# Layer norms of a decoder layer: where the channel sums are made, where their results are kept, and when the weights behind them are loaded

### Which function is being tuned?

```python
u = x * (1 + sc1) + sh1
m, ... = mixer(u, ...)            # ends with concat(y_conv, y_ssm) @ w_out, 2048 -> 1024 channels
x = layer_norm(ALPHA * x + (1 + g1) * m, ln1_g, ln1_b)
v = x * (1 + sc2) + sh2
hid = jnp.square(jax.nn.relu(jnp.einsum('bld,df->blf', v, w_up)))      # 1024 -> 4096
x = layer_norm(ALPHA * x + (1 + g2) * jnp.einsum('blf,fd->bld', hid, w_down), ln2_g, ln2_b)
```

### Which lines change?

1. **Sums on GpSimd.** GpSimd adds the 8 float32 blocks of a tile into `lsum` as they are evicted (`ln_sum`, 7 adds). TensorE multiplies ones with that one block: one float32 matmul where there were eight. For the last half tile it takes `lsum` of seven blocks and the eighth by itself (`split=True`). `ln_adds` is gone.
2. **Sum and 1/std stay in PSUM.** ScalarE makes the mean's square straight from bank 6, VectorE the variance (one instruction instead of three), and ScalarE writes Exp into bank 7. Per block VectorE then subtracts the mean from x in place (step `c`, reads bank 6) and multiplies with 1/std into `lt1` (step `s`, reads bank 7): 16 steps in the order `NORM`, spread over the next tile's evictions (`NORM_D`, `NORM_DN`). TensorE may start a tile's `ln_stats` only when the steps of the tile before it are all done.
3. **Samples in one bank.** The samples' 8 units go side by side into one bank and are evicted by one pair of instructions; their sum over blocks is a reduction on VectorE, their norm four instructions over all blocks. Their statistics in the first norm move behind the last tile.
4. **w_out blocks in U.** Two more w_out blocks lie in `U`, which the mixer is done with, and no longer in x's place. x of tile 1536 is loaded in one piece, without a wait on TensorE.
5. **w_up loads between sums.** GpSimd issues MLP blocks 0 and 1 after two of tile 1536's seven adds, block 2 after two more, the rest after the last.

The core of the diff:

```diff
-                (1, 1): (w3(U[:, 14336:16384]), d_u, 1), (2, 0): (w3(r2b(6144, 2048)), d_wo[0], 1), (2, 1): (w3(r2b(7168, 2048)), d_wo[1], 1),
+                (1, 1): (w3(U[:, 14336:16384]), d_u, 1), (2, 0): (w3(U[:, 10240:12288]), d_wo[0], 1), (2, 1): (w3(U[:, 12288:14336]), d_wo[1], 1),
...
+        NORM = [("c", 0), ("c", 1), ("c", 2), ("s", 0), ("c", 3), ("s", 1), ("c", 4), ("s", 2), ("c", 5), ("s", 3), ("c", 6), ("s", 4), ("c", 7), ("s", 5), ("s", 6), ("s", 7)]
+        NORM_DN = {2: NORM[0:3], 3: NORM[3:6], 4: NORM[6:8], 5: NORM[8:11], 6: NORM[11:14], 7: NORM[14:16]}
...
-            def ln_stats(L, p, order):
+            def ln_stats(L, p, order, split=False):
                 t0, n = order[p]
-                pe.wait_ge(*(v_res, 120 + 8 * (p + 1)) if L is LN[1] else (L["v_x"], 8 * (p + 1)))
                 if p >= 1:
-                    pe.wait_ge(L["v_stat"], 4 * (p - 1) + 3)
-                mm(pe, pb[6][:, 0:n], [(ones, X1(kk, t0, n)) for kk in range(8)]).then_inc(L["p_mean"], 1)
+                    pe.wait_ge(L["v_ln"], ln0(order, p))
...
+                else:
+                    pe.wait_ge(L["l_sum"], sum0(order, p) + 7)
+                    pe.matmul(pb[6][:, 0:n], lhsT=ones, rhs=lsum[:, 0:n], start=True, stop=True).then_inc(L["p_mean"], 1)
+                    pe.wait_ge(L["a_lsq"], unit0(order, p) + 8)
+                mm(pe, pb[7][:, 0:n], [(onesb[:], sqS[:, kk, :] if n == NS else sqt2[:, kk, 0:n]) for kk in range(8)]).then_inc(L["p_msq"], 1)
...
             def ln_rstd(L, p, order):
                 n = order[p][1]
-                act.wait_ge(L["v_stat"], 4 * p + 3)
...
+                A(lvar[:, 0:n], pb[6][:, 0:n], AF.Square, scale=2.0 ** -10).then_inc(L["a_rstd"], 1)
+                act.wait_ge(L["v_stat"], p + 1)
+                A(lvar[:, 0:n], lvar[:, 0:n], AF.Ln, bias=LN_EPS).then_inc(L["a_rstd"], 1)
+                act.wait_ge(L["a_rstd"], 3 * p + 2)
+                A(pb[7][:, 0:n], lvar[:, 0:n], AF.Exp, scale=-0.5).then_inc(L["a_rstd"], 1)
...
+            def ln_norm(L, p, order, step):
                 t0, n = order[p]
...
+                if what == "c":
+                    stt(X, pb[6][:, 0:n], -(2.0 ** -10), X).then_inc(L["v_ln"], 1)
+                else:
...
+                    tt(lt1[kk % 4][:, 0:n], X, pb[7][:, 0:n], ALU.mult).then_inc(L["v_ln"], 1)
...
-            pool.wait_ge(p_st, 32)
-            pool.wait_ge(v_tA, 32)
-            pool.wait_ge(l_dec, 16)
-            pool.dma_start(out=r2b(6144, 2048), in_=w_out_d[2]).then_inc(d_wo[0], 16)
-            pool.dma_start(out=r2b(7168, 2048), in_=w_out_d[6]).then_inc(d_wo[1], 16)
+            pool.dma_start(out=U[:, 10240:12288], in_=w_out_d[2]).then_inc(d_wo[0], 16)
+            pool.dma_start(out=U[:, 12288:14336], in_=w_out_d[6]).then_inc(d_wo[1], 16)
...
-            for i in range(4):
-                if i >= 2:
-                    sp.wait_ge(mm_o, 38)
-                sp.dma_start(out=R2[:, 4096 + i * 1024:5120 + i * 1024], in_=x_d[3][:, i * 1024:(i + 1) * 1024]).then_inc(d_xin[3] if i < 2 else d_x3, 16)
+            sp.dma_start(out=R2[:, 4096:8192], in_=x_d[3]).then_inc(d_xin[3], 16)
```

More of the change, by code:

```diff
@@ new lines, in ln_stats, with out_pairs @@
+                mm(pe, pb[7][:, 0:n], [(onesb[:], sqS[:, kk, :] if n == NS else sqt2[:, kk, 0:n]) for kk in range(8)]).then_inc(L["p_msq"], 1)
+            def out_pairs(kd, t0, n):
+                cb, cc = divmod(kd, 2)
+                return [(OUTB[cb, h][0][:, kk, cc * 128:(cc + 1) * 128], ymix[:, h * 8 + kk, t0:t0 + n]) for h in range(2) for kk in range(8)]
+            for p, (t0, n) in enumerate(ORDER1):
+                if n == NS:
+                    g = unit0(ORDER1, p)
+                    pe.wait_ge(s_dve, 10)
+                    pe.wait_ge(g_dve, 8)
+                    pe.wait_ge(LN[0]["v_x"], g - 5)
+                    for kd in range(8):
+                        last = mm(pe, bank_o(g)[:, kd * NS:(kd + 1) * NS], out_pairs(kd, t0, n))
+                    last.then_inc(mm_o, 1)
+                    ln_stats(LN[0], p - 1, ORDER1)
+                    continue
@@ new lines, in ln_norm @@
+            def ln_norm(L, p, order, step):
+                t0, n = order[p]
+                what, kk = step
+                X = X1(kk, t0, n)
+                if what == "c":
+                    stt(X, pb[6][:, 0:n], -(2.0 ** -10), X).then_inc(L["v_ln"], 1)
+                else:
+                    dve.wait_ge(L["v_ln"], ln0(order, p) + NORM.index(("c", kk)) + 1)
+                    if kk == 0:
+                        dve.wait_ge(L["a_rstd"], 3 * p + 3)
+                    done = sum(0 if m == NS else 8 for _, m in order[:p]) + kk - 3
+                    if done >= 1:
+                        dve.wait_ge(L["a_ln"], done * (2 if L is LN[0] else 1))
+                    tt(lt1[kk % 4][:, 0:n], X, pb[7][:, 0:n], ALU.mult).then_inc(L["v_ln"], 1)
@@ L1226, in dve_program, with sum_samples @@
+            def sum_samples(L):
+                dve.tensor_reduce(out=lsumS, in_=Xt[4].rearrange("p k t -> p t k"), axis=AX.X, op=ALU.add).then_inc(L["v_sum"], 1)
             L = LN[0]
+            bk = lambda b: b[:, 0:128].rearrange("p (k j) -> p k j", j=NS)
             for p, (t0, n) in enumerate(ORDER1):
+                g = unit0(ORDER1, p)
+                if n == NS:
+                    dve.wait_ge(mm_o, g + 1)
+                    tt(Xt[4], bk(bank_o(g)), mod[:, 16:24, 1:17], ALU.mult).then_inc(v_xs, 1)
+                    dve.wait_ge(v_xs, 1)
+                    tt(Xt[4], Xt[4], xs[:], ALU.add).then_inc(L["v_x"], 1)
+                    dve.wait_ge(L["v_x"], g + 1)
+                    sum_samples(L)
+                    ln_moments(L, p - 1, ORDER1)
+                    continue
@@ L1252, in dve_program @@
-            dve.wait_ge(L["a_ln"], 56)
+                        for step in NORM_D.get(kd, ()):
+                            ln_norm(L, p - 1, ORDER1, step)
+                    if p == 4:
+                        for step in NORM_D.get(kd + 1, ()):
+                            ln_norm(L, 2, ORDER1, step)
+            ln_moments(L, 3, ORDER1)
+            ln_samples(L, 3, ORDER1, V_L1G, V_L1B)
+            dve.wait_ge(L["v_ln"], ln0(ORDER1, 4))
             tt(dts[:], Xt[4], mod[:, 32:40, 1:17], ALU.mult).then_inc(L["v_sv"], 8)
```

304 lines of the change are left out of this document (168 added, 136 removed).

### What does the profiler show before the change?

The page is one execution under the profiler, slowest core; times in us unless marked ns, Lnnn a source line. Parts: engine busy times, 40 slices in busy tenths (PEclk is TensorE's granted clock), DMA queues, the critical chain, the costliest instruction groups (busy, mean ns, idle before and its releaser), DMA issues.

```text
span 1340.1 us, 21639 instructions; the slowest of 8 cores (1328.8 to 1340.1 us)
## 1 busy us (share of the span) xinstructions
PE 1142.6 (85%) x7249; PEld 567.9 (42%) x7249; DVE 784.2 (59%) x1060; ACT 537.5 (40%) x865; POOL 347.2 (26%) x379
## 2 busy tenths in 40 slices
PE   0089979749999998897999768999999999999973
PEld 0034434215555544443344323444444444444452
DVE  1089968796888898884144523444344444434785
ACT  0077854215666666662145414401310320133454
POOL 1121142224556554551033312100000000000354
PEclk9999979869999999998999878999999999998987
DMA  9990056962766722128300060331221221210113
GB/s 228 222 173 8 1 120 188 289 226 47 104 108 101 116 43 52 37 48 202 117 1 1 1 110 1 45 51 33 35 45 33 39 41 32 47 34 3 63 64 125
DMA packets 32969, 108.29 MB, mean 81 GB/s; under 512 B 4080, under 2 KB 6768, under 8 KB 31584
## 3 DMA queue, kind: packets, MB, share of 16 engines
q0 software_dynamic: 17792, 45.56, 23.1%
q1 hardware_dynamic: 12768, 52.99, 12.1%
q10 hardware_dynamic: 2304, 8.39, 1.6%
HBM read 126.26 MB, written 26.21 MB: 114 GB/s over the span
## 4 chain that ended last, share of the span: by engine, by line
PE 52%; DVE 20%; DMA 9%; issue 9%; ACT 6%; POOL 1%; DVEq 0%; ACTq 0%; POOLq 0%; SPq 0%
PE PS L42 51%; DVE s_R L901 10%; DVE s_R L893 7%; ACT s_R L599 5%; DMA s_WR<-w_ada 5%; DMA s_WR<-w_out 3%; DMA nss<-s_R 1%; POOL s_U L1436 1%; DVE s_U L893 1%; DMA s_R<-sts 1%; DVE s_R L1016 1%; DVE s_U L898 1%; PE PS L446 1%; DMA s_WR<-w_up 1%; ACT s_U L599 0%
## 5 line engine op out<-in xcount | busy, mean ns | idle before, releaser
L42 PE MATMUL PS<-s_R,s_WR 128*128 128x512 bf16 (+2 forms) x3024 | 545.6, 339 | 23.6 <-DMA s_WR<-w_up 10.9
L42 PEld LDWEIGHTS PS<-s_R,s_WR 128*128 128x128 bf16 x3024 | 256.6, 99 | 308.2 <-issue 43.7
L42 PE MATMUL PS<-s_U,s_WR 128*128 128x512 bf16 (+1 forms) x1440 | 278.9, 339 | 20.6 <-ACT s_R L599 10.5
L901 DVE SCALAR_TENSOR_TENSOR s_R<-PS,s_mod,s_R 128x512 f32<-128x512 f32 (+1 forms) x168 | 121.1, 723 | 175.9 <-PE PS L42 163.1
L599 ACT ACTIVATE s_U<-PS 128x512 f32<-128x512 f32 (+1 forms) x160 | 78.2, 511 | 317.2 <-PE PS L42 312.1
L599 ACT ACTIVATE s_R<-PS 128x1024 f32<-128x1024 f32 (+4 forms) x207 | 151.5, 755 | 108.8 <-PE PS L42 47.8
L893 DVE TENSOR_TENSOR s_R<-PS,s_U 128x512 bf16<-128x512 f32 (+1 forms) x160 | 91.4, 586 | 155.0 <-ACT s_U L599 154.8
L42 PEld LDWEIGHTS PS<-s_U,s_WR 128*128 128x128 bf16 x1440 | 118.1, 98 | 142.3 <-issue 27.8
L1436 POOL TENSOR_TENSOR s_U<-s_U 128x512 f32<-128x512 f32 (+2 forms) x88 | 91.0, 1045 | 271.6 <-DVE s_U L893 271.6
L901 DVE SCALAR_TENSOR_TENSOR s_R<-s_R,s_vecs 128x1024 f32<-128x1024 f32 (+1 forms) x96 | 127.8, 1331 | 38.2 <-ACT s_R L599 33.9
L893 DVE TENSOR_TENSOR s_R<-PS,s_R 128x512 f32<-128x512 f32 (+1 forms) x162 | 122.1, 792 | 23.7 <-PE PS L42 15.8
(11 more groups left out here) (152 smaller groups left out, 843.5 us busy)
## 6 DMA issues: line engine op xcount, KB each, us to landing
s_R<-x SPq DMA_DIRECT2D x7, 2048.0 KB, 22.6
s_WR<-w_in POOLq DMA_DIRECT2D x36, 256.0 KB, 11.1
s_R<-sts SPq DMA_DIRECT2D x16, 512.0 KB, 7.3
zscr<-s_R ACTq DMA_DIRECT2D x16, 512.0 KB, 6.5
nss<-s_R SPq DMA_DIRECT2D x16, 512.0 KB, 4.9
s_WR<-w_ada POOLq DMA_DIRECT2D x32, 256.0 KB, 7.4
s_R<-zscr SPq DMA_DIRECT2D x16, 512.0 KB, 3.4
s_WR<-w_up POOLq DMA_DIRECT2D x16, 512.0 KB, 5.4
```

Source lines behind the costliest of these rows:

```text
L42: last = pe.matmul(out, lhsT=l, rhs=m, start=(i == 0), stop=(i == len(pairs) - 1))
L901: return dve.scalar_tensor_tensor(out=out, in0=in0, scalar=s, in1=in1, op0=op0, op1=op1)
```

### What were the times without the change?

| | us |
|---|---|
| median of 3 runs (lowest, highest) | 1342.67 (1341.55, 1344.48) |
| the profiled execution | 1342.49 |
| its span on core 3, first to last instruction | 1340.1 |
| spans of the 8 cores | 1328.8 to 1340.1 |
| TensorE busy | 1142.6 (85%) |
| VectorE busy | 784.2 (59%) |
| ScalarE busy | 537.5 (40%) |
| GpSimd busy | 347.2 (26%) |

### Did it help?

New time over old: 0.9369, so faster.

| | us |
|---|---|
| median of the changed kernel (lowest, highest) | 1258.29 (1254.62, 1261.58) |
| median of the kernel before, on the same chip | 1343.58 |
| ratio, with its 95% interval | 0.9369 (0.9327 to 0.9411) |
| the profiled execution, its span on core 6 | 1260.83, 1259.3 |
| TensorE, VectorE, ScalarE, GpSimd busy | 1085.6, 771.5, 536.2, 327.7 |

Executions come in two states, and the ratios rest on the fast ones alone, while the median before (1342.67 without it) and those of experiments 5, 8 and 10 each include one slow execution.

A forecast was written before the change was run, and what follows sets the result against it. TensorE was taken to bound the kernel, with time to gain only around the full MLP. First norm 62 plus second norm 17.4 net gave 79.4 off 1340.1, span 1260.7, plus 2.4: 1263, range 1251 to 1277.

The forecast's parts named there:

- Means, 24.0: First norm: seven of eight f32 matmuls per mean go, 6.0 us for each of four tiles, 24.0 us gained.
- x and w_up, 13.4: First w_up unit: earlier loads remove TensorE's 10.9 us wait and the 2.5 us slow restart, 13.4 us gained.
- Samples, 12.3: First norm: samples' statistics behind the last tile save 9.9 us of waiting and 2.4 of slow clock, 12.3 us.
- Normalising the last tile inside w_up, 13.1: Early w_up: ScalarE's outputs no longer wait on GpSimd's adds and hold the relu, 13.1 us gained.
- The second norm's loop, 18.9: Second norm: 18.9 us from one mean to the next instead of 22.40, with VectorE as the bound.
- Rival B: Second norm: TensorE stays the bound as VectorE's steps overlap better, means 16.4 us apart; 1241, chance 0.06.
- The slow clock, 1.7, 1.8 and 1.0: Second norm: slow restarts after TensorE's idles take back 1.7, 1.8 and 1.0 us of the gain.
- The opening, 8.1: Start of the second norm: the samples and two units take 8.1 us as before, slow clock included.
- The tail, 7.8: End of the second norm: the store and the end behind ScalarE's last output stay at 7.8 us.
- A: Both norms: GpSimd's adds hold up VectorE, some 19 us in the second norm, nothing in the first; 1282, chance 0.07.
- C: First norm: transfers late, x's last quarter competing with w_out or w_up's first blocks landing late; 1266 to 1276, chance 0.14.
- D: More slow clock: 1.8 us per second-norm restart, and 3 us before the first norm's last tile; 1270, chance 0.12.

The follow-up runs named there:

- experiment 5: The changed kernel again, unaltered, as the measure for three later runs; measured 1259.08, ratio 0.9390 to the kernel before.
- experiment 8: Changed kernel with the samples' statistics of the first norm back behind the last tile's second unit; measured 1268.01, ratio 0.9456.
- experiment 10: Changed kernel with second-norm statistics behind the fourth unit (sixth for half tiles), ScalarE's 1/std before its squares, last store in two pieces; 1245.39, ratio 0.9283.
- experiment 1: Changed kernel with TensorE summing the 8 float32 blocks of a prompt tile itself again, GpSimd adding nothing; measured 1308.39, ratio 0.9768.
- experiment 7: Changed kernel with second-norm statistics behind four units instead of two, and ScalarE's 1/std ahead of its squares; measured 1250.47, ratio 0.9325.
- experiment 6: Changed kernel with 1/std of the second norm's prompt tiles written to SBUF instead of PSUM; measured 1270.66, ratio 0.9482.
- experiment 3: Changed kernel with w_up loads behind all seven adds of the last tile instead of between them; measured 1264.30, ratio 0.9443.

### Why was the prediction right, and where its steps missed?

- **The bound.** Full MLP, gains around it: shown. First norm 62 forecast, 61.5 measured (1212.20 less 1150.68): 42.3 up to the first w_up unit, where the terms come to 41.6, and 19.3 behind it, where they come to 20.2. First w_up unit 746.1 forecast, 745.84 measured.
- **Means, 24.0.** 6.0 per tile measured from start to start; undone (experiment 1), 19.7 up to the first w_up unit and 6 behind it.
- **x and w_up, 13.4.** The wait is gone. Undone singly, the two edits cost 6.8 and 8.4; undoing both was not tried. w_out in U was taken at 0. TensorE's waits on w_out ahead of the first mean come to 8.8 us (7.1 and 1.7), before to 8.3 (5.4 and 2.8), in experiment 5 to 8.3 and in experiment 7 to 6.9: no cost shows.
- **Samples, 12.3.** The samples' statistics take 0.34 us (745.50 to 745.84) where 10.5 stood, and the 2.3 us of slow clock behind them are gone: 12.5 came. That the place alone gives all of it isn't shown: undone alone in the new kernel it is 8.8. The norm of the tile ahead has no `ln_adds` there, which may be the difference; what the place alone gave in the kernel before was not tried.
- **Normalising the last tile inside w_up, 13.1.** From the end of its squares to the second norm it was 409.7 us (802.51 to 1212.20) and is 395.4 (755.30 to 1150.68): 14.3 gained, the new wait of 0.49 already off. No experiment undoes this part alone.
- **New waits, 1.4.** Measured 0.99, 0.30 and 0.49, 1.8 in all.
- **The second norm's loop, 18.9: right in size, partly for a wrong reason.** 19.3 measured, where two of its terms miss in opposite directions, which is luck. The eight subtractions take 4.8 us, not 5.4: they followed each other in 0.60. And where I had "the next unit 1.73" ahead of the third eviction, the variance starts 2.07 behind the squares' sum, as ScalarE squares two blocks first, and takes another 0.60 itself, which I had left out. The means of tiles 0, 1 and 2 came 20.9, 40.2 and 61.0 us into the stage (22.3, 41.3, 60.3 forecast, without slow clock). TensorE idled 2.73, 4.43, 7.00 and 4.19 us ahead of the last four (2.7, 4.3, 6.8, 4.3 forecast). But "VectorE becomes the bound" holds only for the chain: it worked 15.5 us and idled 5.3 between the first two variances, and order alone (experiment 7) made TensorE the bound between the first two means; behind them waits of 2.9 to 5.2 us stayed. Rival B's rate was there to be had, not by faster steps as I put it, but by four evictions ahead of the variance instead of two, with ScalarE's order changed beside it.
- **The slow clock, 1.7, 1.8 and 1.0: mis-sized.** I added 4.5. The mean and squares behind the four waits cost 1.5, 2.7, 1.4 and 0.9 more than at full speed, 6.5 in all. That is also what the stage from tile 0's mean to ScalarE's last output took more than I had laid out without the clock: 82.4 instead of 75.9.
- **The opening, 8.1: mis-sized.** The samples' part took 6.8 us (1150.68 to 1157.44), and the mean of tile 0 came at 20.9, 1.4 us sooner than the 22.3 laid out.
- **The tail, 7.8: the term that missed by most.** 5.3 from ScalarE's last output (1254.03) to the end. I carried over whole what stood there before. It is no matter of the core: 7.7 to 7.8 on all eight before, 5.2 to 5.5 on all eight now, though the last store takes 4.7 us from issue to landing in both. Where the other 2.5 us went stays open.
- **The stage as a whole:** 110.5 forecast with its clock term, 108.6 measured. The opening (1.4 less) and the tail (2.5 less) outweigh the clock (2.0 more), so the total is closer than its terms. The measured time, 1258.3, lies 4.7 below the forecast and in its range: 1.4 of that is the span, 0.9 the time around it (1.5 where I took 2.4), and the rest that the profiled execution stands 2.5 above the median.
- **Rivals.** A did not come, and experiment 6 shows that it would have but for PSUM: 12.3 us for the products alone, where I had said 19, 0.7 for each add. C and E: no wait on w_up or x. D came in part: the clock was lower in the second norm (0.84), 6.5 us instead of 4.5, and full in the last tile of the first.

### What carries over to other kernels?

A cheap engine's slow add beats a fast engine's fast one where the second stands in the chain and the first beside it: ask which engine has a gap at the moment when the data is there. Where two engines wait for each other once per tile, count how much independent work stands ahead of each wait, and look at the third engine between them; moving two units in front, and ScalarE's short step ahead of its squares, brought 8.7 us here without a single instruction less. And a per-token operand that VectorE reads while GpSimd works is worth leaving in PSUM (12.3 us here).

### What did the runs show of the hardware that I had not expected?

**The wait at the SBUF is whole, not a slower rate.** In experiment 6 a product that started inside an add ended 0.54 to 0.55 us after the add's end, whether that was 0.96 or 0.62 us away (1203.09 for the product of 1202.47, which took 1.17). So it looks as if it stands until the add is over and then runs. The Trainium skill (SBUF — State Buffer, Who interferes with whom) has both halves of it: two SBUF inputs contend with GpSimd's reads, one does not. The trace agrees with 1.50 against 0.68.

**Equal idle, unequal clock.** After 2.73 us of idle the changed kernel's mean and squares of 1190.88 took 1.84 and 2.30 us; after the same 2.73 us at the same place experiment 8 took 0.93 and 1.72:

```profile
1199.08 1.10 PE L536 MATMUL PS<-s_U,s_cst 128*128 128x512 f32 x2 [2.73 <-POOL s_U L1518]
1200.01 1.89 PE L42 MATMUL PS<-s_U,s_onesb 128*128 128x512 bf16 x8
```

So the length of the idle in front doesn't tell whether a restart is at 1.2 or 2.4 GHz, and a term for it in a forecast is a range: 0 to 1.5 us here, and 1.8 (experiment 8, 1218.43 to 1222.79) to 2.7 behind the 4.43. Nor does it take an idle: in experiments 1, 3 and 8 TensorE ran partly at the slow clock right behind the samples' units of the first norm, with no wait ahead (in experiment 3 mean and squares took 4.36 us, from 711.61 to 715.97, against 2.67 in the changed kernel).
